# A four-engine encoder kernel on eight cores: the first loads cut by 512 tokens, and the first norm and GLU done half by half

### Which function is being tuned?

```python
def rmsnorm(x, g):
    xf = x.astype(jnp.float32)
    y = xf * lax.rsqrt(jnp.mean(xf * xf, axis=-1, keepdims=True) + EPS)
    return (y * g.astype(jnp.float32)).astype(x.dtype)
...
    for i in range(DEPTH):                                      # DEPTH = 2
        h = rmsnorm(x, g_mix[i])
        proj = h @ w_in[i]                                      # (B, S, IN_COLS)
        zq, zf, zi, zog, zglu, zga, zgb = jnp.split(proj, SPLITS, axis=-1)
        # mixer A: gated linear recurrence from zq, zf, zi, zog -> y_a
...
        # mixer B: Conformer convolution module
        u = zglu + b_glu[i]
        u = u[..., :CONV_WIDTH] * jax.nn.sigmoid(u[..., CONV_WIDTH:])   # GLU, CONV_WIDTH = 512
        u = causal_dwconv(u, conv_w[i], conv_b[i])              # kernel width 31
        u = jax.nn.silu(layernorm(u, ln_g[i], ln_b[i]))
        y_b = u @ w_br_b[i]
        y = jax.nn.sigmoid(zga) * y_a + jax.nn.sigmoid(zgb) * y_b
        x = x + y @ w_out[i]
        # gated MLP with a causal depthwise conv of width 3, then a gated per-layer embedding
...
    return rmsnorm(x, g_final)
```

### What does the change do?

The loads of the first 512 tokens of x go out as before. GpSimd's queue now waits for the fifth of them, then loads the first weight block in three pieces: the sigmoid side of cc 0, the other side of cc 0, and, once the third tile of the second 512 tokens has landed, cc 1. The small constants and the tap weights follow these pieces, where they led the queue before. The loads of the second 512 tokens wait until the first piece has landed. In the first stage, TensorE does the norm's sums of t = 0, then the GLU of cc 0 and cc 1 for t = 0, then the norm's sums of t = 1, and then the rest of the GLU; ScalarE takes all squares of t = 1; VectorE builds all 16 taps between the GLU outputs (two after each), where four were built before the norm. The other stages keep their order.

```diff
--- before.py
+++ after.py
@@ -89,6 +89,9 @@
     return out
 
 
+GLU = [(cc, t, i) for cc in range(4) for i in range(2) for t in range(2)]
+GLU0 = [(0, 0, 0), (0, 0, 1), (1, 0, 0), (1, 0, 1), (0, 1, 0), (0, 1, 1), (1, 1, 0), (1, 1, 1)] + GLU[8:]
+GLUT0 = [(0, 0), (1, 0), (0, 1), (1, 1), (2, 0), (2, 1), (3, 0), (3, 1)]
 LAYER = [("mix", k, n) for k, n in (
     (("glu", 0), 4096), (("glu", 1), 4096), (("h", 0), 3072), (("h", 1), 3072), (("v",), 4096), (("h", 2), 3072), (("h", 3), 3072),
     (("gb", 0), 4096), (("brb",), 4096), (("gb", 1), 4096), (("ga", 0), 4096), (("bra",), 4096), (("ga", 1), 4096),
@@ -252,6 +255,7 @@
                             blocks.append(wpk[l, i, :, 0:n])
 
         s_slot = [sem("slot%d" % i) for i in range(NSLOT)]
+        s_first = [sem("first%d" % i) for i in range(2)]
         w_used = {}
 
         def wview(key, k, n, off=0):
@@ -337,8 +341,10 @@
         def ple_pair(st, i):
             return (i + st[2]) % 3
 
-        def glu_bank(st, cc, i):
-            return (cc * 4 + i + (2 if st == (1, "mix", 0) else 0)) % 6
+        def glu_bank(st, cc, t, i):
+            if before(st) is None:
+                return GLU0.index((cc, t, i)) % 6
+            return (cc * 4 + i * 2 + t + (2 if st == (1, "mix", 0) else 0)) % 6
 
         def dst_of(st):
             return hp if st[1] == "ple" and st[2] == 1 else hh
@@ -354,11 +360,10 @@
 
 
         def pe_norm(e, st, t):
-            l, kind, hf = st
-            b = t
+            b = 6 + t
             e.wait_ge(*last(b))
             for kc in range(8):
-                if kc % 2 == 0:
+                if t or kc % 2 == 0:
                     e.wait_ge(s_nsqa.h, s_nsqa.at((st, t, kc)))
                 else:
                     e.wait_ge(s_nsqd.h, s_nsqd.at((st, t, kc)))
@@ -464,23 +469,25 @@
             e.matmul(bank(4), ones, osq[c % 2], start=True, stop=True).then_inc(s_ss.h, s_ss.tick((st, c)))
             emptied[4] = s_osl, (st, c)
 
-        def pe_glu(e, st, cc):
+        def pe_glu(e, st, cc, t, i):
             l, kind, hf = st
             key = (l, hf, "glu", cc // 2)
-            if cc % 2 == 0:
+            first = before(st) is None
+            if first and cc == 0 and t == 0:
+                e.wait_ge(s_first[i].h, s_first[i].at(key))
+            elif cc % 2 == (1 if first and cc < 2 else 0) and t == 0 and i == 0:
                 e.wait_ge(*w_in(key))
-            for i, (s_, free) in enumerate(((s_glub, s_sg), (s_glua, s_u))):
-                wv = wview(key, 8, 128, (cc % 2) * 2048 + i * 1024)
-                for t in range(2):
-                    b = glu_bank(st, cc, i * 2 + t)
-                    e.wait_ge(*last(b))
-                    for kc in range(8):
-                        if cc == 0 and i == 0:
-                            e.wait_ge(s_h.h, s_h.at((st, t, kc)))
-                        ins = e.matmul(bank(b), wv[:, kc, :], hh[kc][t], start=kc == 0, stop=kc == 7)
-                    ins.then_inc(s_.h, s_.tick((st, cc, t)))
-                    emptied[b] = free, (st, cc, t)
-                    w_used[key] = s_, (st, cc, t)
+            s_, free = ((s_glub, s_sg), (s_glua, s_u))[i]
+            wv = wview(key, 8, 128, (cc % 2) * 2048 + i * 1024)
+            b = glu_bank(st, cc, t, i)
+            e.wait_ge(*last(b))
+            for kc in range(8):
+                if cc == 0 and i == 0:
+                    e.wait_ge(s_h.h, s_h.at((st, t, kc)))
+                ins = e.matmul(bank(b), wv[:, kc, :], hh[kc][t], start=kc == 0, stop=kc == 7)
+            ins.then_inc(s_.h, s_.tick((st, cc, t)))
+            emptied[b] = free, (st, cc, t)
+            w_used[key] = s_, (st, cc, t)
 
         def pe_conv(e, st, g):
             b = 5 + g // 2 % 3
@@ -561,10 +568,17 @@
 
         def pe_mixer(e, st):
             l, kind, hf = st
-            for cc in range(4):
-                pe_glu(e, st, cc)
-                if cc == 0 and before(st):
-                    pe_sums(e, before(st), 1)
+            if before(st) is None:
+                for cc, t, i in GLU0[0:4]:
+                    pe_glu(e, st, cc, t, i)
+                pe_norm(e, st, 1)
+                for cc, t, i in GLU0[4:16]:
+                    pe_glu(e, st, cc, t, i)
+            else:
+                for cc, t, i in GLU:
+                    pe_glu(e, st, cc, t, i)
+                    if (cc, t, i) == (0, 1, 1):
+                        pe_sums(e, before(st), 1)
             for i in range(2):
                 pe_gate(e, st, i)
                 for g in range(8 * i, 8 * i + 8):
@@ -745,8 +759,7 @@
 
         def pe_all(e):
             e.wait_ge(s_const.h, s_const.at("ones"))
-            for t in range(2):
-                pe_norm(e, (0, "mix", 0), t)
+            pe_norm(e, (0, "mix", 0), 0)
             for st in STAGES:
                 if st == END:
                     pe_end(e)
@@ -769,7 +782,7 @@
 
         def act_norm_squares(e, st, t):
             l, kind, hf = st
-            for kc in range(0, 8, 2):
+            for kc in range(8) if t else range(0, 8, 2):
                 e.wait_ge(s_x[kc][t].h, s_x[kc][t].at(hf))
                 if t:
                     e.wait_ge(s_nsum.h, s_nsum.at((st, 0, kc)))
@@ -786,8 +799,7 @@
         def act_norm_root(e, st, t):
             rs = nrs[st[2]][t]
             e.wait_ge(s_nsum.h, s_nsum.at((st, t, 7)))
-            b = 6 + t if st[2] else t
-            e.activation(out=rs, in_=bank(b), func=AF.Ln, bias=EPS, scale=1.0 / D).then_inc(s_nln.h, s_nln.tick((st, t)))
+            e.activation(out=rs, in_=bank(6 + t), func=AF.Ln, bias=EPS, scale=1.0 / D).then_inc(s_nln.h, s_nln.tick((st, t)))
             e.wait_ge(s_nln.h, s_nln.at((st, t)))
             e.activation(out=rs, in_=rs, func=AF.Exp, scale=-0.5).then_inc(s_nroot.h, s_nroot.tick((st, t)))
 
@@ -856,13 +868,12 @@
             e.wait_ge(s_osl.h, s_osl.at((st, c)))
             e.activation(out=osd[c % 2], in_=osd[c % 2], func=AF.Exp, scale=-0.5).then_inc(s_osd.h, s_osd.tick((st, c)))
 
-        def act_glu(e, st, cc):
-            for t in range(2):
-                e.wait_ge(s_glub.h, s_glub.at((st, cc, t)))
-                if cc:
-                    e.wait_ge(s_u.h, s_u.at((st, cc - 1, t)))
-                e.activation(out=sgt[t], in_=bank(glu_bank(st, cc, t)), func=AF.Sigmoid, bias=cvc(st[0], C_BGLU + 4 + cc)).then_inc(
-                    s_sg.h, s_sg.tick((st, cc, t)))
+        def act_glu(e, st, cc, t):
+            e.wait_ge(s_glub.h, s_glub.at((st, cc, t)))
+            if cc:
+                e.wait_ge(s_u.h, s_u.at((st, cc - 1, t)))
+            e.activation(out=sgt[t], in_=bank(glu_bank(st, cc, t, 0)), func=AF.Sigmoid, bias=cvc(st[0], C_BGLU + 4 + cc)).then_inc(
+                s_sg.h, s_sg.tick((st, cc, t)))
 
         def act_conv(e, st, i):
 
@@ -905,10 +916,15 @@
 
         def act_mixer(e, st):
             l, kind, hf = st
-            for cc in range(4):
-                act_glu(e, st, cc)
-                if cc == 0 and before(st):
-                    act_root(e, before(st))
+            if before(st) is None:
+                for cc, t in GLUT0:
+                    act_glu(e, st, cc, t)
+            else:
+                for cc in range(4):
+                    for t in range(2):
+                        act_glu(e, st, cc, t)
+                    if cc == 0:
+                        act_root(e, before(st))
             for i in range(4):
                 act_conv(e, st, i)
             act_gate1(e, st, 0)
@@ -1243,20 +1258,19 @@
                             in1=wtap_sb[:, g * 36:g * 36 + 36].unsqueeze(2).to_broadcast([128, 36, 32]),
                             op=ALU.mult).then_inc(s_tap.h, s_tap.tick((st, g)))
 
-        def dve_glu(e, st, cc):
-            l, kind, hf = st
-            for t in range(2):
-                b = glu_bank(st, cc, 2 + t)
-                e.wait_ge(s_glua.h, s_glua.at((st, cc, t)))
-                e.wait_ge(s_sg.h, s_sg.at((st, cc, t)))
-                if cc == 1 and t == 0 and before(st):
-                    e.wait_ge(s_asum.h, s_asum.at((before(st), 1)))
-                e.scalar_tensor_tensor(out=u[cc][:, :, t * 128:t * 128 + 128], in0=bank(b).rearrange("p (f q) -> p q f", q=4),
-                                       scalar=cvc(l, C_BGLU + cc), in1=sgt[t].rearrange("p (f q) -> p q f", q=4),
-                                       op0=ALU.add, op1=ALU.mult).then_inc(s_u.h, s_u.tick((st, cc, t)))
-                i = cc * 2 + t
-                for g in range(2 * i, 2 * i + 2) if before(st) else range(4 + 3 * i // 2, 4 + 3 * (i + 1) // 2):
-                    dve_tap(e, st, g)
+        def dve_glu(e, st, cc, t):
+            l, kind, hf = st
+            b = glu_bank(st, cc, t, 1)
+            e.wait_ge(s_glua.h, s_glua.at((st, cc, t)))
+            e.wait_ge(s_sg.h, s_sg.at((st, cc, t)))
+            if cc == 1 and t == 0 and before(st):
+                e.wait_ge(s_asum.h, s_asum.at((before(st), 1)))
```

(38 more changed lines are left out.)

### What did one profiled run look like?

How to read it: one execution, slowest core, us unless ns; L and a number is a source line. 1 busy time by engine, 2 the same in 40 slices (tenths; PEclk the granted TensorE clock), 3 DMA queues, 4 the chain that set the end, 5 groups by cost and what they waited for, 6 DMA issues and landing times.

```text
span 2171.7 us, 30860 instructions; the slowest of 8 cores (2146.6 to 2171.7 us)
## 1 busy us (share of the span) xinstructions
PE 2052.8 (95%) x10352; PEld 973.7 (45%) x10352; DVE 1412.4 (65%) x1859; ACT 1152.4 (53%) x1504; POOL 113.2 (5%) x182
## 2 busy tenths in 40 slices
PE   5889999899999999999998899989999999999995
PEld 2544445354444444444354444534444444444442
DVE  6366484665799359953775556666469962997276
ACT  2476536662677147722437552575447741875155
POOL 0000000000000000000000000000000000000005
PEclk9999999899999999999998899999999999999997
DMA  9354353425443464355452434424344245434535
GB/s 197 70 124 90 65 96 71 88 50 102 79 69 57 79 107 74 51 94 98 79 102 59 79 68 87 89 59 79 68 88 78 53 81 98 95 59 69 93 69 155
DMA packets 56783, 182.85 MB, mean 84 GB/s; under 512 B 5132, under 2 KB 22328, under 8 KB 44856
## 3 DMA queue, kind: packets, MB, share of 16 engines
q0 software_dynamic: 23408, 140.89, 37.6%
q1 hardware_dynamic: 33224, 39.98, 6.4%
HBM read 304.91 MB, written 16.82 MB: 148 GB/s over the span
## 4 chain that ended last, share of the span: by engine, by line
PE 81%; DVE 7%; ACT 5%; issue 3%; DMA 3%; SPq 0%; DVEq 0%; ACTq 0%; POOLq 0%
PE ps L638 28%; PE ps L352 24%; PE ps L658 14%; PE ps L609 5%; PE ps L480 4%; PE ps L686 2%; DVE arena L1175 1%; ACT L812 1%; ACT arena L812 1%; ACT arena L883 1%; DVE arena L1085 1%; PE ps L729 1%; DVE arena L1410 1%; PE ps L433 1%; DVE x_sb L1413 1%
## 5 line engine op out<-in xcount | busy, mean ns | idle before, releaser
L638 PE MATMUL ps<-h_sb,ws_sb 128*128 128x512 bf16 x2816 | 609.1, 379 | 0.0
L352 PE MATMUL ps<-h_sb,ws_sb 128*128 128x512 bf16 x1792 | 428.7, 393 | 38.5 <-ACT arena L817 24.9
L1395 DVE SCALAR_TENSOR_TENSOR arena<-arena,cv_sb 128x1024 f32<-128x1024 bf16 x352 | 433.2, 1281 | 40.9 <-ACT arena L1001 38.1
L638 PEld LDWEIGHTS ps<-h_sb,ws_sb 128*128 128x128 bf16 x2816 | 275.1, 98 | 332.2 <-issue 1.2
L658 PE MATMUL ps<-arena,ws_sb 128*128 128x512 bf16 x1408 | 305.2, 379 | 0.0
L352 PEld LDWEIGHTS ps<-h_sb,ws_sb 128*128 128x128 bf16 x1792 | 177.6, 101 | 256.9 <-issue 73.6
L760 ACT ACTIVATE arena<-x_sb 128x1024 bf16<-128x1024 f32 x88 | 92.9, 1055 | 363.3 <-DVE x_sb L1402 257.4
L996 ACT ACTIVATE arena<-ps 128x1024 bf16<-128x1024 f32 x176 | 180.1, 1023 | 118.6 <-PE ps L638 113.4
L1001 ACT ACTIVATE arena<-ps,cv_sb 128x1024 f32<-128x1024 f32 x176 | 211.7, 1203 | 10.2 <-DVE arena L1371 10.2
L658 PEld LDWEIGHTS ps<-arena,ws_sb 128*128 128x128 bf16 x1408 | 137.4, 98 | 166.1 <-issue 0.9
L1473 POOL DMA_DIRECT2D ws_sb<-wpk x152 | 80.5, 532 | 1942.3 <-PE ps L352 774.4
(11 more groups left out here) (148 smaller groups left out, 2050.4 us busy)
## 6 DMA issues: line engine op xcount, KB each, us to landing
ws_sb<-wpk POOLq DMA_DIRECT2D x92, 1024.0 KB, 10.2
ws_sb<-wpk POOLq DMA_DIRECT2D x32, 704.0 KB, 8.2
ws_sb<-wpk POOLq DMA_DIRECT2D x16, 768.0 KB, 8.6
x_sb<-xT SPq DMA_DIRECT2D x32, 256.0 KB, 9.3
outT<-arena SPq DMA_DIRECT2D x32, 256.0 KB, 3.3
ws_sb<-wpk POOLq DMA_DIRECT2D x12, 512.0 KB, 7.5
arena<-scr_rs SPq DMA_DIRECT2D x11, 512.0 KB, 3.7
scr_u<-arena SPq DMA_DIRECT2D x8, 512.0 KB, 6.8
```

Source lines behind the costliest of these rows:

```text
L352: ins = e.matmul(out, w_, r_, start=i == 0, stop=i == len(pairs) - 1)
L638: ins = e.matmul(bank(2 * p + t), wv[:, kc, hs(ji)], hh[kc][t], start=kc == 0, stop=kc == 7)
L1395: e.scalar_tensor_tensor(out=ac, in0=z[:, k:k + T], scalar=cvc(l, C_FW + (gv * 22 + j) * 3 + k), in1=ac, op0=ALU.mult, op1=ALU.add).then_i ...
```

### What were the times without the change?

| | |
|---|---|
| time, median of 3 runs (lowest to highest) | 2176.05 us (2167.34 to 2357.97) |
| profiled execution: time | 2173.32 us |
| its span on the slowest core (all cores: 2146.6 to 2171.7) | 2171.7 us |
| TensorE busy | 2052.8 us (95%) |
| VectorE busy | 1412.4 us (65%) |
| ScalarE busy | 1152.4 us (53%) |
| chain that ended last, TensorE's share | 81% |
| TensorE busy, 0 to 20 us | 2.41 us |
| TensorE busy, 20 to 36 us (granted clock 0.79) | 10.87 us |
| TensorE busy, 36 to 60 us | 24.00 us |
| TensorE busy, 60 to 90 us | 25.37 us |
| DMA share of 0 to 20, 20 to 36, 36 to 60, 60 to 90 us | 0.88, 1.02, 0.83, 0.44 |

### What was predicted before the run?

The prediction took the convolution's wait for u from DRAM as the limit: u leaves 3 to 5 us later, its store gives back 2, so the convolution starts 1 to 3 us later: 2176 us, range 2164 to 2190.

### What happened to the run time?

About level: a run takes 0.44% more time than it did.

| | before | after |
|---|---|---|
| median of 18 runs (lowest) | 2167.46 us (2162.89) | 2178.28 us (2171.57) |
| profiled execution: time, span of its slowest core | 2173.32, 2171.7 us (core 0) | 2178.55, 2177.0 us (core 1) |
| TensorE busy | 2052.8 us | 2063.4 us |

The ratio after to before is 1.0044, 95% interval 1.0034 to 1.0054: 9.5 us of 2167, a small loss but a measured one. In some runs a whole die had a lower clock; the ratios leave them out, the medians of the table do not, which is why these lie 10.8 us apart. The two profiled spans differ by only 5.3 us, as the one of before was taken in an execution 5.9 us above its median.

The account below looks back on a forecast made before the run.

Parts of the forecast that it names:

- TensorE begins the GLU about 9 us sooner, at 20 us: Start of the kernel: TensorE begins the GLU at about 20 us instead of 29.2, gaining up to 9 us for four of sixteen groups.
- The second half of x lands at 28 to 31 us: Loads: the second 512 tokens, held until about 18 us and sharing queues with weights, land at 28 to 31 us, not 22.1.
- Squares, sums and root take some 3 us more, h is complete at 37 to 40 us: Norm: after some 3 us more and eight scalings of 5.3 us in all, h is complete 3 to 6 us later than 34.1.
- From complete h, 12.6 us to the last u of cc 1: VectorE: four GLU outputs of 1.12 us and six taps of 1.35 us follow; u leaves at 50 to 52 us.
- The store gives back 2 us of its 11.65, as less prefetch is ahead of it: Store of u to DRAM: it starts with less prefetch left ahead, expected to give back 2 us of its 11.65.
- The wait for u sets the end: Before the convolution: TensorE's 4.6 us wait for u from DRAM sets the end, so u's leaving at 47.3 us matters.
- The convolution starts 1 to 3 us later and nothing behind it changes: Sum of the steps: the convolution, at 68.9 us before, starts 1 to 3 us later; the rest of the kernel stays.
- The other side: x lands by 24 us, u leaves 3 us early, 2166 us: Strongest opposite case: u leaves 3 us earlier into idle queues, the whole 4.6 us wait and a little more goes: 2166 us.

### Why was the prediction wrong?

The prediction was a time of 2176 us, where three runs of the kernel before had put it at 2176.05: no change that can be told from noise, with the convolution 1 to 3 us later. Measured were 2178.28 against 2167.46, a ratio of 1.0044 (1.0034 to 1.0054), a loss of 9.5 us.

**The main cause.** The change puts the channel sums of the second 512 tokens on TensorE behind the two GLU groups of cc 1 for the first 512. An engine's list runs in order, so the sums, which need only x, waited for weights: in the kernel after, on its slowest core, the last square was ready at 27.9 us and the sums began at 37.8, the two groups having waited 7.2 us for their weights and run 5.0. Everything of the second half of h hangs on those sums. With this order alone, on the loads of the kernel before, the root behind the sums began at 43.6 us (24.7 before, medians of the cores), the convolution at 76.8 (67.9 before, 75.4 with the whole change), and the kernel was as slow as with the whole change: 1.0047 (1.0032 to 1.0062).

**A second cause beside it.** The second half of x is held until the first weight piece has landed, and further weights wait for x. From 10 to 20 us the DMA engines moved 155 GB/s against 321 before, at a busy share of 0.71 against 1.02. The four further blocks of weights were issued some 4 us later (the first of them at 25.4 us against 21.6) and then stood before the store of u (the GLU's output, stored to DRAM and loaded back for the convolution). With the change less the bad place of the sums, the last of them landed at 59.8 us (53.7 before), the block behind it at 64.6 (58.0) and the store of u at 65.0 (59.2): in both kernels the store landed within 1.2 us of the weights that had been queued ahead of it. With the loads of the change alone the kernel took 1.0028 (1.0016 to 1.0040), and with the change less the bad place of the sums 1.0035 (1.0016 to 1.0053). The two causes run in parallel, which is why they don't add up: with the sums put first the GLU ended at 61.2 us, 9.1 earlier, yet the convolution still waited for u until 73.3, and then ran its first 72 products in 9.8 us instead of 7.9, at the lower clock behind the wait. Only with the sums first and x no longer held did it start at 69.0 (67.9 before) and the ratio fall to 1.0014 (1.0004 to 1.0024). What this last 0.14% is made of is open, and no run puts the sums first on the loads of the kernel before.

Step by step:

- *TensorE begins the GLU about 9 us sooner, at 20 us.* It did, at 17.2 us. The part of the GLU behind the complete h got shorter by it (21.8 us instead of 25.6, medians), but h came 13.2 us later.
- *The second half of x lands at 28 to 31 us.* The last tile landed at 28.7 us (median of the cores; 23.2 before).
- *Squares, sums and root take some 3 us more, h is complete at 37 to 40 us.* This step failed. The sum priced the work and left out the place in TensorE's list. From the last square's start to the scaling's start it took 14.0 us (27.22 to 41.24, slowest core), and h was complete at 46.6 (48.5 by the medians). With the sums ahead of cc 1, h was complete at 37.4 (median), within the forecast's range: the 11.1 us between the medians are the place of the sums. The new lines of the diff show it, `pe_norm(e, st, 1)` after `GLU0[0:4]`, together with the piece of weights those groups need, which is asked for only once part of the second half of x has landed.
- *From complete h, 12.6 us to the last u of cc 1.* Measured 12.2 (46.6 to 58.8).
- *The store gives back 2 us of its 11.65, as less prefetch is ahead of it.* It took 4.7 us (58.83 to 63.48), so 7 us came back. But the term was of a chain that no longer set the end. With h in time and the loads of the change the store took 14.4 us instead of 10.0 (medians): the further weights had been issued later and were still ahead of it, so the sign would have been wrong had h been on time.
- *The wait for u sets the end.* True of the kernel before on its profiled core alone, where 4.6 us were spent in it and 2.7 more in the lower clock behind it. On the other seven cores TensorE's own list set the start of the convolution, before as after.
- *The convolution starts 1 to 3 us later and nothing behind it changes.* It started 3.6 us later on the slowest cores, 7.5 by the medians of all cores with complete records. The single core of the page was a poor base: it had the wait to lose, the others had not. The second half of the sentence is neither shown nor refuted: the distance was still 8.3 us after 5000 products and 3.5 after 7000; in between lies a stretch where cores of one kernel differ by up to 7.7 us.
- *The other side: x lands by 24 us, u leaves 3 us early, 2166 us.* It did not come; no run here was faster than the kernel before.

The range of 2164 to 2190 us did hold the time, by luck in part: it was built around a base of three runs that lies 8.6 us above the median of 18, about as much as the loss that was not forecast.

### What carries over to other kernels?

When work is moved forward in an engine's list, look at what it is now in front of: price the wait of the moved work as if it were part of everything behind it. A short step that a long chain hangs on (here eight products, 1.9 us) goes ahead of bulk work that may have to wait for a load.

A handshake between loads ("the next only when this has landed") frees bandwidth only if something else uses it; look at the busy share of the stretch, and follow which small transfer later stands behind the backlog. When two chains are of nearly the same length, undoing one part of a change shows little in the time; read the events in the trace and undo both. And look at several cores before calling a wait the limit: here one of eight had it.

### What was not expected of the hardware?

A load of x that shares the DMA engines with queued weights gets little of them. Tiles of 256 KB took 9.3 us to land in the kernel before (core 0, 5 to 20 us), and 30.7 us (core 7, the eight of the second half) in the run that queued the cc 1 piece and four whole blocks of weights just before them. The issue rows of the two, and then the DMA queues of that second run from 25 to 48 us, when both had work, on core 0 and on core 7 (packets, MB, share of 16 engines; q0 is GpSimd's queue with the weights, q1 SyncE's with x):

```profile
x_sb<-xT SPq DMA_DIRECT2D x12, 256.0 KB, 9.3
...
x_sb<-xT SPq DMA_DIRECT2D x8, 256.0 KB, 30.7
```

```profile
q0 software_dynamic: 490, 3.07, 83.8%
q1 hardware_dynamic: 483, 0.88, 17.1%
...
q0 software_dynamic: 575, 2.78, 74.0%
q1 hardware_dynamic: 569, 1.04, 25.5%
```

The queues moved equal numbers of packets, but a packet of the weights' queue took 0.63 and 0.47 us of an engine and one of x's 0.13 and 0.17 (share times 16 times 23 us, over packets). So x got about a quarter of the engines' time at most. The Trainium skill, in "DMA: Bandwidth & Descriptors", section "Queues, rings and completion order", says that each DMA engine goes round robin between the queues it has work for, a packet at a time. By that rule the queues get equal numbers of packets and not equal time; the traces agree, on all eight cores of that run: the two counts of a core differ by 4% at most (541 and 523 on core 1).

Bytes per second alone mislead here: from 30 to 40 us, with weights in the queues, the engines were as busy (share 0.98 and 1.04) as from 10 to 20 us before (1.02), but moved 155 and 166 GB/s instead of 321.
